# Feed-forward's end: twelve folding sums stand earlier in VectorE's order

### What is the reference?

```python
def _rmsnorm(x, g):
    xf = x.astype(jnp.float32)
    y = xf * lax.rsqrt(jnp.mean(xf * xf, axis=-1, keepdims=True) + EPS) * g.astype(jnp.float32)
    return y.astype(x.dtype)
...
        h = _rmsnorm(x, W['g_pre_ffn'][l])
        ff = jnp.square(jax.nn.relu(h @ W['w_ff1'][l])) @ W['w_ff2'][l]
        x = x + _rmsnorm(ff, W['g_post_ffn'][l])
```

### What does the change do?

The four sums `M_AT[0] + M_AT[1]` go from behind the last step to the end of the last chunk's fourth step (`fold_left`). The eight sums `M_AT[3] + M_AT[5]` and `M_AT[1] + M_AT[6]` go into the last step, two of them behind each piece's `out_sum` (`fold_right`). `acc_unit` goes; the counts of `top_set` follow the new order.

```diff
@@ pool
-                pool.wait_ge(top_set, j + 1)
+                pool.wait_ge(top_set, 4 + j + 1)
@@ dve
+            def fold_left(j):
+                last = ("down", (len(CHUNKS) - 1, 1))
+                dve.wait_ge(w_split, W0 + op_of(last, 2) + 1)
+                dve.wait_ge(w_summed, 4 * (SUM_ORDER.index(last) + 1))
+                dve.wait_ge(*summed(4 * (NSTEP - 6) + j))
+                dve.tensor_tensor(acc[:, j, 0:HT], M_AT[0][j], M_AT[1][j], ALU.add).then_inc(top_set, 1)
+
+            def fold_right(j):
+                dve.wait_ge(*summed(4 * (NSTEP - 2) + j))
+                dve.wait_ge(top_set, 4 + j + 1)
+                dve.tensor_tensor(M_AT[1][j], M_AT[3][j], M_AT[5][j], ALU.add).then_inc(top_set, 1)
+                dve.wait_ge(*summed(4 * (NSTEP - 1) + j))
+                dve.wait_ge(top_set, 8 + 2 * j + 1)
+                dve.tensor_tensor(acc[:, j, HT:T], M_AT[1][j], M_AT[6][j], ALU.add).then_inc(top_set, 1)
+
             for s in range(NSTEP):
                 c, i = divmod(s, 7)
                 ms = split_in(s)
                 for j in range(4):
                     out_sum(s, j)
+                    if s == NSTEP - 1:
+                        fold_right(j)
...
                 for m in ms[4:]:
                     hid_lo(m)
+                if s == NSTEP - 4:
+                    for j in range(4):
+                        fold_left(j)
                 if s == NSTEP - 2:
                     for j in range(4):
                         dve.wait_ge(*summed(4 * (NSTEP - 4) + j))
...
-            def acc_unit(j):
-                top = acc[:, j, 0:HT], acc[:, j, HT:T]
-                dve.wait_ge(*summed(NGRP - 4 + j))
-                dve.wait_ge(unit_done, OUT_UNITS)
-                dve.wait_ge(top_set, j + 1)
-                dve.tensor_tensor(top[0], M_AT[0][j], M_AT[1][j], ALU.add).then_inc(top_set, 1)
-                dve.wait_ge(top_set, 4 + 3 * j + 1)
-                dve.tensor_tensor(M_AT[1][j], M_AT[3][j], M_AT[5][j], ALU.add).then_inc(top_set, 1)
-                dve.wait_ge(top_set, 4 + 3 * j + 2)
-                dve.tensor_tensor(top[1], M_AT[1][j], M_AT[6][j], ALU.add).then_inc(top_set, 1)
-
             def acc_add(j):
-                dve.wait_ge(top_set, 4 + 3 * j + 3)
+                dve.wait_ge(top_set, 8 + 2 * j + 2)
...
             for j in range(4):
-                acc_unit(j)
                 acc_add(j)
                 if j:
                     ff_square(j - 1)
```

### What did one profiled run look like?

How to read it: one execution, slowest core, us unless ns; L and a number is a source line. 1 busy time by engine, 2 the same in 40 slices (tenths; PEclk the granted TensorE clock), 3 DMA queues, 4 the chain that set the end, 5 groups by cost and what they waited for, 6 DMA issues and landing times.

```text
span 1968.9 us, 34002 instructions
## 1 busy us (share of the span) xinstructions
PE 1901.8 (97%) x13428; PEld 1830.3 (93%) x13428; DVE 1456.7 (74%) x1636; ACT 843.9 (43%) x1280; POOL 698.5 (35%) x428
## 2 busy tenths in 40 slices
PE   7999999999999999999999999899999999999996
PEld 7988998989989899989999999898999999999996
DVE  6788765897478874887845752798787878778887
ACT  5347323472235722465234431574544555343332
POOL 3323222122222322222123334144555445554475
PEclk9999999999999999999999999999999999999998
DMA  5231224112241212312274434234434464444234
GB/s 178 70 96 33 66 59 133 45 44 66 58 134 44 70 40 74 118 44 77 88 235 120 131 98 153 69 110 155 147 135 152 135 213 157 156 164 137 88 99 176
DMA packets 215869, 215.02 MB, mean 109 GB/s; under 512 B 18851, under 2 KB 168995, under 8 KB 215715
## 3 DMA queue, kind: packets, MB, share of 16 engines
q1 hardware_dynamic: 215714, 212.86, 33.6%
HBM read 148.81 MB, written 64.01 MB: 108 GB/s over the span
## 4 chain that ended last, share of the span: by engine, by line
PE 81%; DVE 8%; ACT 4%; DMA 3%; issue 2%; POOL 1%; SPq 0%; POOLq 0%; ACTq 0%; DVEq 0%
PE psum L612 42%; PE psum L1314 25%; PE psum L1085 3%; PE psum L1028 2%; PE psum L1007 1%; PE psum L1018 1%; PE psum L1061 1%; ACT gate_logits L1413 1%; PE psum L436 1%; DMA h_lo<-x_d 1%; DVE h_lo L1929 1%; PE psum L1065 1%; DVE mix L2254 1%; DVE x_again L2260 0%; DVE h_lo L2265 0%
## 5 line engine op out<-in xcount | busy, mean ns | idle before, releaser
L612 PE MATMUL psum<-h_hi,w_hi 128*128 128x352 f32 x1644 | 368.6, 332 | 24.4 <-DVE h_lo L1919 12.0
L612 PE MATMUL psum<-h_hi,w_lo 128*128 128x352 f32 x1548 | 335.0, 324 | 0.0
L612 PE MATMUL psum<-h_lo,w_hi 128*128 128x352 f32 x1548 | 334.4, 324 | 0.0
L410 POOL CAST w_hi<-w_raw 128x1024 fp32r<-128x1024 f32 x60 | 77.8, 1297 | 714.9 <-PE psum L612 709.1
L612 PEld LDWEIGHTS psum<-h_hi,w_hi 128*128 128x128 f32 x1644 | 274.8, 190 | 45.4 <-issue 27.1
L612 PEld LDWEIGHTS psum<-h_hi,w_lo 128*128 128x128 f32 x1548 | 266.4, 189 | 0.0
L612 PEld LDWEIGHTS psum<-h_lo,w_hi 128*128 128x128 f32 x1548 | 264.3, 189 | 0.0
L412 POOL TENSOR_TENSOR w_lo<-w_raw,w_hi 128x1024 fp32r<-128x1024 f32 x60 | 167.8, 2797 | 4.8
L2002 DVE SCALAR_TENSOR_TENSOR arena<-arena,conv_w_now 128x1024 f32<-128x1024 f32 x120 | 164.4, 1370 | 2.6
L2035 DVE TENSOR_TENSOR_SCAN arena<-arena 128x128 f32<-128x128 f32 (+7 forms) x64 | 92.6, 1448 | 2.2
L1505 ACT ACTIVATE arena<-psum 128x128 f32<-128x128 f32 (+7 forms) x64 | 41.6, 649 | 117.2 <-PE psum L1018 117.2
(11 more groups left out here) (438 smaller groups left out, 4910.6 us busy)
## 6 DMA issues: line engine op xcount, KB each, us to landing
w_raw<-in_w_in SPq DMA_DIRECT2D x60, 512.0 KB, 4.0
w_raw<-in_w_ff SPq DMA_DIRECT2D x80, 256.0 KB, 3.9
hid_d<-h_lo_plain SPq DMA_DIRECT2D x14, 1056.0 KB, 4.2
g_d<-gate_logits SPq DMA_DIRECT2D x24, 528.0 KB, 2.7
gates<-g_d SPq DMA_DIRECT2D x24, 528.0 KB, 3.7
x_again<-hid_d SPq DMA_DIRECT2D x46, 264.0 KB, 3.5
h_lo_plain<-hid_d SPq DMA_DIRECT2D x36, 264.0 KB, 3.0
h_hi_plain<-in_w_ff SPq DMA_DIRECT2D x36, 256.0 KB, 5.7
```

The lines of the kernel that those rows point to most:

```text
L410: pool.tensor_copy(wh[:, s, :, :], raw[:, s, :, :]).then_inc(w_hi_set, 1)
L612: mm = pe.matmul(ps[:, b0 + g, 0:GW], w[:, k, :], x[:, k, g * GW:(g + 1) * GW], start=(k == 0 and w is w_hi and x is xh), stop=(k == kt - ...
```

### What were the times without the change?

| | before |
|---|---|
| median of 3 runs | 1973.7 us (1969.7 to 1975.91) |
| profiled execution, its own time | 1971.12 us |
| span of the profile | 1968.9 us |
| TensorE matmul busy | 1901.8 us (97%) |
| VectorE busy | 1456.7 us (74%) |
| ScalarE busy | 843.9 us (43%) |
| GpSimd busy | 698.5 us (35%) |
| chain that ended last, by engine | PE 81%, DVE 8%, ACT 4%, DMA 3% |
| mean granted TensorE clock | 0.99 of full speed |

### What happened to the run time?

Run time stayed within half a per cent, up by 0.49%.

The kernel with the change took 1982.67 us in the median of 15 runs (1975.67 to 1984.9), the kernel before 1971.16 us in 15 runs on the same chips. The ratio is 1.0049, with a 95% interval of 1.0041 to 1.0057: about 9.7 us slower (0.0049 x 1971.16); the two medians lie 11.5 us apart. The 15 runs lie in two groups, six from 1975.67 to 1979.02 and nine from 1982.39 to 1984.9; the profiled execution, 1978.99 us with a span of 1977.2 us, belongs to the lower one.

What follows compares the result with a forecast made beforehand. TensorE and VectorE were taken to share the bound behind the last step. The first unit ending 10.5 to 12.5 us later, less waits and slow products given back, plus possible new slow products, made +7 us: 1981 us, range 1975 to 1988.

Steps and rivals of the forecast that it cites:

- VectorE's last additions: Near the end of the kernel, at 1949.81 before: forecast to come 5 to 9 us later, with what follows unchanged.
- Six sums ahead of the last take: Last step: six sums at 1.68 us, 10 us, precede the last piece, so TensorE starts whole-width units near 1910 to 1912.
- The second gate: First whole-width unit: its last quarter waits for the low part behind all eight sums, 13.4 us, ending near 1915.5 to 1917.5.
- Slow products of the change's own: After TensorE's long idle time: it may bring slow products of its own, about 1.5 us.
- Given back at the end: Late units behind the last step: TensorE's wait of 2.5 us and slow products, some 1.5 us, come back.
- The wait of 2.42 us for the reload of the residual: VectorE behind the last step: this wait is also given back, since GpSimd meets less of VectorE.
- The left sums, "up to 2 us": Four left-quarter sums moved to an earlier step with idle time: their price put at up to 2 us.
- The strongest way to no loss: Last step: sums at 0.7 us, TensorE starts near 1905, waits cover the shift, about 1971 us; chance of within 0.3%: 0.27.

### Why was the prediction right?

The prediction was 1981 us, 1975 to 1988, with 0.66 for slower; measured were 1982.67 us and a ratio of 1.0049. The direction and the mechanism held; of the terms, some were sized wrongly and cancelled. That the two times lie so close is in part luck: the forecast added 7 us to a median of 3 runs, 1973.7 us, and the kernel before took 1971.16 us in the median of 15. By the ratio the loss was 9.7 us.

**The main cause.** The eight sums of the right quarter now stand in VectorE's order between the takes of the last step's four pieces, and TensorE may start the first whole-width unit only when the last piece has been taken. With the right sums alone in the last step and the left ones back where they were, the kernel took 1977.29 us, ratio 1.0029, and TensorE idled 9.48 us in front of that unit; before it was 1.19 us, after the change 9.35. With the right sums put back behind the last step and the left ones left early, the time was 1971.34 us, ratio 0.9998. So the right sums make some 5.7 of the 9.7 us; the left sums' early place makes the rest only together with them. With the left sums alone TensorE's first unit also started 5.1 us later than before, but waits behind it (TensorE's 2.48 us, VectorE's 2.42 us) took that up.

**The account of the profiled runs.** TensorE's own times give it, after against before (a step is one of the seven half products of the last chunk):

| what | us |
|---|---|
| already late before any moved sum ran (first take of the fourth step 1866.09, then 1867.12) | +1.03 |
| wait in front of the last step but one (start 1881.57, then 1883.60, less 1.03) | +1.00 |
| wait in front of the first whole-width unit (1.19, then 9.35) | +8.16 |
| first unit at the lower clock (5.86, then 8.18) | +2.32 |
| from the twelve late units to the sum over rows (14.38, then 11.74): the wait for VectorE is gone | -2.64 |
| from that sum to the next (10.03, then 8.37): no products at the lower clock | -1.66 |
| sum | +8.21 |

The spans differ by 8.3 us (1968.9 and 1977.2). VectorE's last additions came 8.26 us later, where the forecast had 5 to 9.

**Six sums ahead of the last take, 10 us, and a start at 1910 to 1912: right, by two errors.** The unit started at 1910.72. The six sums cost 8.3 us, not 10: the first take started at 1899.75 and the last at 1909.92, 10.17 us for three rounds, less three takes of 0.62. The forecast took each sum at 1.68 us as behind the last step, where VectorE's additions and GpSimd's alternate without pause, on top of the takes' own time. But a round of one take and two sums, 3.37 to 3.42 us, is as long as two of GpSimd's subtractions (3.4 us, half of the 6.79 us that four of them take meanwhile). The take isn't held up, 0.69 us, and the sums behind it took 1.19 and 1.59 us in the first round; that the take passes while GpSimd has its turn is a reading of these times, which no run tests. The takes also began 1.86 us later than before (1897.89): 1.03 us is the lateness that was there already, for which the forecast had no term, and the rest fits the wait of 1.00 us that the left sums brought.

The Trainium skill, in "SBUF — State Buffer", section "Who interferes with whom", says that a VectorE instruction with two SBUF inputs contends with a GpSimd instruction that reads SBUF, and that one with at most one SBUF input, outside the 2-port performance modes, does not. By that rule the takes (one input from PSUM) are free and the sums are not; the traces agree: 0.69 us for a take in the middle of GpSimd's work, 1.15 to 1.63 us for a sum beside GpSimd, and 0.70 us for a sum of the same size in the kernel before (at 1909.07) that began when GpSimd stood between two instructions.

**The second gate, the low part of the last hidden tile behind all eight sums: real, but it cost nothing in the profiled run.** The first unit needs that low part for its last quarter. It was done at 1915.75, inside the forecast's 1915.5 to 1917.5. The unit reached that quarter only at 1917.44, its products having run at the lower clock. With all four takes ahead of the sums, and the low part behind them, TensorE started after 2.56 us, then stopped for 11.45 us inside the unit, and the time was 1985.55 us.

**Slow products of the change's own, about 1.5 us: right in kind, 2.32 us in size.** The granted clock was 0.51 in the 5.2 us behind the wait. With 56 useless products on TensorE during the wait the first unit kept the higher clock, but the second gate then took 0.53 us of it, and the time, 1981.43 us, was not told apart from that of the change.

**Given back at the end, 2.5 us of TensorE's waiting in front of the sum over rows and 1.5 us of slow products behind it: right,** 2.64 and 1.66 us. The wait of 2.42 us for the reload of the residual went too, but isn't a further gain: VectorE waited for ScalarE there, 1.07 us, since TensorE's late units had moved.

**The left sums, "up to 2 us": the step that was under-sized.** The forecast took their place for one with idle time. In VectorE's order they stand ahead of low parts that TensorE needs two steps on. In the profiled run they took 3.32 us and made TensorE wait 1.18 us, for 0.17 before; the low part that it waited for ended 0.10 us before TensorE went on. In three other kernels with the same place of the left sums the wait was 2.01, 2.13 and 2.49 us; products at about half clock followed, that step ended late, and the four sums behind it fell together with GpSimd's work, 2.42 to 3.55 us a pair for 1.32. In the run with the useless products the last step's takes then began at 1903.96 instead of 1899.75. With the left sums one step later and all else as in the change, the time was 1978.05 us, ratio 1.0034, with none of 8 runs above 1981.01; with the change nine of 15 were above 1982 and the other six below 1979.1. That this is what sets the upper nine apart is inferred from those other kernels: no profile of the changed kernel fell among them, and the two ratios' intervals overlap. The mean granted clock was 0.985 to 0.988 in the upper nine and 0.987 to 0.990 in the lower six, which fits with more slow products but doesn't show where they lie. On which chip each of the 15 runs was isn't known, so a part of the chips in it isn't ruled out.

**The strongest way to no loss, the six sums at 0.7 us each because GpSimd leaves them room: didn't happen.** GpSimd was busy all through TensorE's wait, 9.40 of 9.40 us.

**Why taking four sums off VectorE's end brought nothing.** With the left sums one step later and the right ones behind the last step, TensorE waited only 1.27 us and the time was still 1972.21 us, ratio 0.9997. The chain that ended last goes through GpSimd's twelve sums and the reload of the residual, 14.09 us in the chain, which waits for them; VectorE waited 4.61 us for it, where it waited 2.42 us before. What it saved became waiting. Before, VectorE's folding ended only 0.6 us behind GpSimd's (1929.28 and 1928.70), and the transfer itself took 12.70 us for 14.09. In the program VectorE waits for the reload ahead of its scaling, which doesn't read `x1`; no run moved that wait.

### What carries over to other kernels?

Where an engine runs its queue in order, a piece of work moved "into idle time" also stands in front of everything behind it in that queue: look up which of those instructions another engine waits for, and price the move by how much later they come, not by the engine's own idle time. Clear all gates of the waiting unit at once (here the last take and the low part), and move work that nobody waits for behind them: with the eight right sums behind both, the loss was gone (1971.34 us). Before shortening one engine's end, see what releases the next stage: here a reload waited for the sums of another engine, so VectorE's saved sums were worth nothing.

### What did the runs show of the hardware?

The length of TensorE's wait alone did not decide whether the clock fell. Waits of 2.01, 2.13, 2.48 and 2.49 us were followed by products at about half clock; a wait of 2.56 us and one of 3.17 us were not, nor were those of 1.2 us. The windows view of the run with the left sums alone has both kinds, behind the wait of 2.49 us and behind that of 3.17 us:

```profile
1883.10:1887.00 3.90, 3.86 (x19) 3.89 (x20) 0.55 (x1) 2.44 (x4) 1.03 (x1) 0.56 0.97 303
...
1905.60:1912.00 6.40, 6.37 (x39) 6.40 (x40) 4.78 (x4) 0.00 (x0) 6.32 (x5) 1.00 0.00 0
```

The granted clock is 0.56 in the first stretch and 1.00 in the second. The Trainium skill, in "TensorE: Matmul & The Clock Gate", section "What's actually happening", has two levels, 1.2 and 2.4 GHz, set by how busy the array has been. The rows agree on the two levels. The runs here don't settle what tells the two waits apart.

A pair of VectorE sums of 528 columns took 1.32 us when GpSimd stood still and up to 3.55 us beside GpSimd's subtractions. In the run with the useless products the last take of the last step but one came 1.56 us later than in the profile after the change (1894.18 and 1892.62). The four sums behind it then took 7.0 us instead of 2.6, and the first take of the last step came 4.21 us later (1903.96 and 1899.75).
